# Queries, keys and values projected first, attention interleaved with the rest of the convolution projection

## The chip, the cores and the metric

The kernel runs on one core of a Trainium2 chip. The metric is the device time of one execution in microseconds (us), the median of several runs. The engines are called PE (TensorE, matrix products), DVE (VectorE), ACT (ScalarE), POOL (GpSimd) and SP (SyncE, which here only issues DMAs). Each follows its own instruction stream in order, and the streams meet at semaphores.

## The reference

The program is a two-layer block on 256 latent and 256 context tokens of width 1024, in float32. Only the first sub-layer of layer 0 is touched:

```python
def mixer_ab(h, hc, w_in, conv_w, sink, w_out, cos, sin, last):
    ...
    g_b, g_c, h_a, q, k, v = jnp.split(h @ w_in, AB_SPLITS, axis=-1)   # 3 x 512, 512, 128, 128 columns
    a_out = g_b * conv_centered(g_c * h_a, conv_w)                      # gated convolution, width 3
    q = apply_rope2d(heads(q, 8), cos, sin)
    k = apply_rope2d(heads(k, 2), cos, sin)
    # 8 query heads of 64, 2 key/value heads; a latent query reads latent keys within 128
    # positions and all 256 context keys; a context query reads the context keys only;
    # each head has a sink logit in its softmax
    att = windowed_attention(q, k, heads(v, 2), kc, vc, sink)
    y = jnp.concatenate([a_out, att], axis=-1) @ w_out
```

The same weights are applied to the context tokens (without the rotary step). A dense SwiGLU, a bidirectional state-space layer, a top-2-of-8 expert SwiGLU and a final norm follow; the change leaves them as they are.

## The kernel before, in words

Activations lie transposed, features on the 128 partitions and the 512 tokens (256 latent, 256 context) along the row. A big product is taken in three float32r products of halves: weights and activations are each split into a high part (ACT copies to float32r, `ACT.Copy`) and a low part (DVE subtracts), and `product` (L460 to L462) issues high x high, high x low, low x high. An output tile is 128 features by 512 tokens in one PSUM bank: 8 blocks of the inner dimension by 3 products, 24 matmuls of 128x512.

Weights come in units of 256 columns (two tiles). SP loads a unit into one of two raw buffers; ACT and DVE split it (the helper `ahead(n)` splits unit n + 2, `split`, L1030 on ACT and L1386 on DVE) into one of two pairs of buffers, once unit n has been used up. The input projection is units 0 to 8: before, `h_a` (units 0, 1), `g_c` (2, 3), `g_b` (4, 5), queries (6, 7), and unit 8 with the keys as one tile and the values as 96 matmuls of 128x128, since values are wanted with tokens on partitions. Units 9 to 12 are the output projection.

ACT copies `h_a` and the queries, keys and values out of PSUM; DVE multiplies `g_c` in, runs the convolution (`conv`, L1430 and L1431) and multiplies `g_b` in. Meanwhile DVE computes the modulation vector of later layers row by row: `dot` (L1401) is one 128x1024 multiply with a sum, 48 of them in this stage, fed by POOL's DMAs (`ada_rows`, L1313); `IN_PACE` says how many follow each unit.

Then comes attention, alone. PE rotates four query tiles and the key tile by a matrix (L561), DVE applies cosine and sine (L1496 to L1498) and copies the keys for both halves of the partitions. 32 steps follow, one for each head and block of 128 query rows: PE makes scores (L576, float32, inner dimension 64; 512 keys for a latent block, 256 for a context block); DVE scales, adds a mask and finds the maximum (L1524 to L1530); ACT takes the exponential with its sum (L1080) and that of the sink; DVE adds, takes the reciprocal and multiplies the row by it (L1538 to L1540); PE transposes (L585), ACT copies the result from PSUM (L1091), and PE multiplies it with the values (L597). The steps are staggered by two or three. ACT and DVE run them as a loop over the two key heads, PE has them written out. After each key head ACT and DVE split the attention result into its halves (L1094, L1544). The output projection starts when all of that is done (`cat_lo`, `att_lo`), and is followed by the sums of squares (L439) for the next norm.

The order of all this is written out by hand in five functions, one for each engine: SP's loads from L342, PE's from L433, ACT's from L980, POOL's from L1301, DVE's from L1353.

## Time and profile before

| | |
|---|---|
| three timed runs | 2177.5, 2177.67, 2166.02 us; median 2177.5 |
| the profiled execution | 2181.01 us, of which its span (first to last instruction) is 2178.9 |
| PE busy | 2062.8 us, 95% of the span |
| DVE, ACT, POOL busy | 1535.0, 1119.5, 95.6 us |
| input projection | from 44.08 us |
| attention's own stretch | 150.49 to 271.87 us |
| output projection | from 271.87 us |
| mean granted clock of PE | 0.95 of full speed |

Times in the profile are microseconds from the start of the span. A float32 matmul leaves two records in the trace, a float32r matmul or a transpose one. The granted clock says at what share of 2.4 GHz PE's array was allowed to run: 1.00, or 0.50 for 1.2 GHz.

### The profile page before, as it was taken

The page shows a single profiled execution, that of the slowest core. Times are in us where ns is not written, and L with a number is a line of the kernel's source. Part 1 is how long each engine was busy: PE and PEld are TensorE (multiplying, and loading weights), DVE is VectorE, ACT ScalarE, POOL GpSimd, SP SyncE. Part 2 cuts the span into 40 slices and gives each one's busy share as a digit, 9 for nine tenths or more (in the row PEclk, how much of TensorE's full clock was granted, in tenths as well). Part 3 has the DMA queues.
Part 4 walks back from the last instruction along what each step waited for, and adds up shares of the span by engine and source line. Part 5 has one row for each costly group of instructions (what it writes and reads, how often), then busy time and mean ns, then how long its engine had stood idle before and what let it go on. Part 6 is the DMA issues. An engine that isn't in the chain of part 4 may idle for free.

```text
span 2178.9 us, 26353 instructions
## 1 busy us (share of the span) xinstructions
PE 2062.8 (95%) x9940; PEld 1679.6 (77%) x9940; DVE 1535.0 (70%) x1602; ACT 1119.5 (51%) x1128; POOL 95.6 (4%) x133
## 2 busy tenths in 40 slices
PE   5989899999899899969998999999999999999997
PEld 3864587888788798856798888888888888888886
DVE  4885626763265545556536989898997989798896
ACT  3223424222221533333436777777777777777774
POOL 0100000000011000033200000000000000000000
PEclk9995899999999889989998999999999999999998
DMA  8650023542366332310036999999999999999992
GB/s 323 205 196 0 1 97 126 184 153 96 111 237 205 105 102 78 97 58 1 1 133 226 367 367 359 349 355 373 359 364 337 364 368 357 350 351 368 363 375 94
DMA packets 245245, 487.83 MB, mean 224 GB/s; under 512 B 9105, under 2 KB 86033, under 8 KB 245009
## 3 DMA queue, kind: packets, MB, share of 16 engines
q1 hardware_dynamic: 233616, 444.36, 57.4%
q0 software_dynamic: 11520, 41.95, 5.5%
q8 instruction: 77, 1.26, 0.2%
q14 instruction: 32, 0.25, 0.0%
HBM read 485.23 MB, written 1.05 MB: 223 GB/s over the span
## 4 chain that ended last, share of the span: by engine, by line
PE 89%; DVE 5%; ACT 3%; issue 2%; DMA 1%; DVEq 0%; SPq 0%; ACTq 0%
PE psum L460 25%; PE psum L461 25%; PE psum L462 25%; PE psum L597 2%; PE psum L576 1%; PE psum L706 1%; PE psum L893 1%; PE psum L439 1%; PE psum L585 1%; PE psum L719 1%; PE psum L863 1%; ACT psum L1177 1%; ACT buffer L1015 1%; DMA buffer<-xT 1%; PE psum L877 1%
## 5 line engine op out<-in xcount | busy, mean ns | idle before, releaser
L1883 DVE TENSOR_TENSOR weight_lo<-buffer,weight_hi 128x2048 fp32r<-128x2048 f32 x336 | 767.9, 2290 | 116.3 <-ACT weight_hi L1254 115.8
L1254 ACT ACTIVATE weight_hi<-buffer 128x2048 fp32r<-128x2048 f32 x336 | 644.3, 1920 | 250.2 <-PE psum L462 250.2
L1386 DVE TENSOR_TENSOR dense_lo<-buffer,dense_hi 128x2048 fp32r<-128x2048 f32 x76 | 174.9, 2301 | 258.6 <-ACT dense_hi L1030 257.8
L460 PE MATMUL psum<-weight_hi,slots_hi 128*128 128x512 f32 x896 | 354.6, 396 | 1.6 <-issue 0.9
L462 PE MATMUL psum<-weight_hi,slots_lo 128*128 128x512 f32 x896 | 349.6, 390 | 0.0
L461 PE MATMUL psum<-weight_lo,slots_hi 128*128 128x512 f32 x896 | 348.8, 389 | 0.0
L1030 ACT ACTIVATE dense_hi<-buffer 128x2048 fp32r<-128x2048 f32 x76 | 145.4, 1913 | 344.8 <-PE psum L462 344.8
L460 PE MATMUL psum<-h_hi,dense_hi 128*128 128x512 f32 (+1 forms) x808 | 305.6, 378 | 17.0 <-DVE h_lo L1358 16.8
L461 PE MATMUL psum<-h_lo,dense_hi 128*128 128x512 f32 (+1 forms) x808 | 306.6, 379 | 0.0
L462 PE MATMUL psum<-h_hi,dense_lo 128*128 128x512 f32 (+1 forms) x808 | 304.7, 377 | 0.0
L460 PEld LDWEIGHTS psum<-weight_hi,slots_hi 128*128 128x128 f32 x896 | 168.3, 188 | 38.4 <-issue 2.7
L462 PEld LDWEIGHTS psum<-weight_hi,slots_lo 128*128 128x128 f32 x896 | 168.2, 188 | 36.1
L461 PEld LDWEIGHTS psum<-weight_lo,slots_hi 128*128 128x128 f32 x896 | 168.4, 188 | 33.3
L460 PEld LDWEIGHTS psum<-h_hi,dense_hi 128*128 128x128 f32 x808 | 155.9, 193 | 49.0 <-issue 14.7
L460 PE MATMUL psum<-weight_hi,hidden_hi 128*128 128x512 f32 x448 | 178.4, 398 | 0.0
L461 PE MATMUL psum<-weight_lo,hidden_hi 128*128 128x512 f32 x448 | 177.7, 397 | 0.0
L461 PEld LDWEIGHTS psum<-h_lo,dense_hi 128*128 128x128 f32 x808 | 155.7, 193 | 28.0
L462 PEld LDWEIGHTS psum<-h_hi,dense_lo 128*128 128x128 f32 x808 | 155.2, 192 | 27.2
L462 PE MATMUL psum<-weight_hi,hidden_lo 128*128 128x512 f32 x448 | 176.2, 393 | 0.0
L1401 DVE SCALAR_TENSOR_TENSOR buffer<-buffer,buffer 128x1024 f32<-128x1024 f32 x128 | 150.3, 1220 | 9.5 <-DMA buffer<-ada_rows 9.5
L462 PEld LDWEIGHTS psum<-weight_hi,hidden_lo 128*128 128x128 f32 x448 | 83.8, 187 | 21.3
L460 PEld LDWEIGHTS psum<-weight_hi,hidden_hi 128*128 128x128 f32 x448 | 84.2, 188 | 20.3
(258 smaller groups left out, 2487.7 us busy)
## 6 DMA issues: line engine op xcount, KB each, us to landing
buffer<-moe_w_gate SPq DMA_DIRECT2D x112, 1024.0 KB, 6.7
buffer<-moe_w_up SPq DMA_DIRECT2D x112, 1024.0 KB, 7.0
buffer<-moe_w_down SPq DMA_DIRECT2D x112, 1024.0 KB, 7.1
buffer<-ada_rows POOLq DMA_DIRECT2D x80, 512.0 KB, 4.7
buffer<-ssd_w_in SPq DMA_DIRECT2D x20, 1024.0 KB, 5.2
buffer<-ffn_w_gate SPq DMA_DIRECT2D x11, 1024.0 KB, 5.3
buffer<-ffn_w_up SPq DMA_DIRECT2D x11, 1024.0 KB, 5.2
buffer<-ab_w_in SPq DMA_DIRECT2D x9, 1024.0 KB, 5.2
```

The costliest lines, as they stand in the source:

```text
L439: last = pe.matmul(stats(b), HT[:, k, b * P:(b + 1) * P], ones[:, 0:1], start=k == 0, stop=k == KD - 1)
L460: pe.matmul(dst, wh, xh, start=start, stop=False)
L461: pe.matmul(dst, wh, xl, start=False, stop=False)
L462: return pe.matmul(dst, wl, xh, start=False, stop=stop)
L576: pe.matmul(psum[:, 4 + s % 2, k0:T], Q[lo:lo + HD, 2 * g + hh // 2, qb * P:(qb + 1) * P], KK[lo:lo + HD, g, k0:T], start=True, stop=True) ...
L585: last = pe.transpose(psum[:, (6, 2)[u % 2], kb * P:(kb + 1) * P], SS[:, u % 3, kb * P:(kb + 1) * P], ident)
L597: last = pe.matmul(psum[lo:lo + HD, hh // 2, qb * P:(qb + 1) * P], V[:, kb, bass.ds(g * HD, HD)], PTS[:, u % 2, kb * P:(kb + 1) * P], star ...
L1030: act.activation(DWH[r][:].rearrange("p k n -> p (k n)"), DRAW[r], ACT.Copy).then_inc(hi_done, 1)
L1254: act.activation(WH[u % PAIRS][:], raw[u % RAWS], ACT.Copy).then_inc(m_hi, 1)
L1386: dve.tensor_tensor(DWL[r][:].rearrange(flat), DRAW[r], DWH[r][:].rearrange(flat).bitcast(F32), ALU.subtract).then_inc(lo_done, 1)
L1401: dve.scalar_tensor_tensor(junk, tile, 1.0, CB[:, s, :], ALU.mult, ALU.mult, accum_out=modf[:, bass.ds(2 * (r + 16) + s + 8 * base, 1)]).t ...
L1883: dve.tensor_tensor(WL[u % PAIRS][:], raw[u % RAWS], WH[u % PAIRS][:].bitcast(F32), ALU.subtract)\
```

## The change

Order of the units: queries 0 and 1 come first, then unit 1 with keys and values, then queries 2 and 3. The 12 convolution tiles (6 to 17, each in four quarters of 6 matmuls, `conv_rows`) come behind: the first four tiles whole (`AHEAD` = 16 quarters), the other eight in quarters between the steps of attention (`FILL`), two to a step and at the last four places one.

Attention has 16 steps in place of 32, each of two blocks: an even step takes two heads of one latent query block (two score products of 512 keys on partitions 0 to 63 and 64 to 127), an odd step one head of both context blocks. The mask is no longer added by DVE but by PE, as a product of the identity with the mask's 128 columns that matter. DVE takes the maximum from PSUM (one instruction for both blocks); the scale goes into ACT's exponential, which also reads PSUM; the division by the sum is no pass over the scores any more: DVE writes a diagonal matrix of reciprocals (`DIA`), and PE multiplies the exponentials with it in float32 (`turned`), in place of the transposes. The result of a step is split into its halves at once (`values_low`). PE's place p in the list is: `turned(p-2)`, `scores(p)`, the convolution quarters, `weighted_values(p-2)`, and the places run from 0 to 17. ACT's and DVE's loops are written out.

The 48 `dot`s are spread further: 21 before the first maximum (7, 3, 3 and four times 2), one for each of the 16 places, and 11 in the output projection; the last vectors made of them (`MOD` 24 to 40, `gains`) come after the output projection's residual adds. The output projection's first two tiles are made side by side, block by block of the inner dimension, as the concatenated result comes in. The table of cosines, sines and masks is half as large and is loaded before unit 2. Some buffers move.

```diff
-IN_PACE = (7, 7, 3, 3, 6, 6, 7, 7, 2)
+AHEAD = 16
+FILL = (2,) * 14 + (1,) * 4
+FILL_DONE = [[t for t in range(6, 18) if AHEAD + sum(FILL[:p - 1]) < 4 * (t - 5) <= AHEAD + sum(FILL[:p])]
+             if p else [] for p in range(20)]
+LOWS = [[t % 2 + 2 * (t // 12) for t in FILL_DONE[p - 1] if t // 2 in (5, 8)] if p else [] for p in range(20)]
+SLOT_PACE = (1,) * 16 + (0,) * 4
+OUT_PACE = (2, 2, 2, 2, 2, 1, 0, 0)
...
-            starts = [2 * CONV_CH, 2 * CONV_CH + 256, CONV_CH, CONV_CH + 256, 0, 256,
-                      3 * CONV_CH, 3 * CONV_CH + 256, 3 * CONV_CH + 512]
+            starts = [3 * CONV_CH, 3 * CONV_CH + 512, 3 * CONV_CH + 256, 2 * CONV_CH, CONV_CH, 0,
+                      2 * CONV_CH + 256, CONV_CH + 256, 256]
             for n, c0 in enumerate(starts):
                 load(n, n % 2, rows(ab_in, c0), first=n < 2)
                 if n == 1:
                     sp.dma_start(CB, A["c_rows"].rearrange("p (s k) -> p s k", s=2)).then_inc(cb_in, 16)
-            sp.dma_start(ropec, A["rope"]).then_inc(rope_in, 16)
+                    sp.dma_start(ropec, A["rope"]).then_inc(rope_in, 16)
...
+            by_rows(0, 0, (0, 1), T, 0, (None, None))
+            pe.wait_ge(lo_done, 2)
...
+            rotate(0, 6, 1, 0)
+            rotate(1, 7, 2, 0)
...
+            rotate(-1, 6, 3, 1)
+            project(2, 0, [4, 5], T, (None, None))
...
+            def conv_rows(c):
+
+                tile, r = 6 + c // 4, c % 4
+                n, t = tile // 2, tile % 2
+                if r == 0:
+                    if t == 0:
+                        pe.wait_ge(lo_done, n + 1)
+                    pe.wait_ge(*((qkv_done, 1 + t), (ha_done, 1 + t), (gc_done, 1 + t), (gb_done, 1 + t),
+                                 (ha_done, 3 + t), (gc_done, 3 + t))[n - 3])
+                for k in (2 * r, 2 * r + 1):
+                    last = product(psum[:, t, :], DWH[n % 2][:, k, t * P:(t + 1) * P], DWL[n % 2][:, k, t * P:(t + 1) * P],
+                                   HTH[:, k, :], HTL[:, k, :], k == 0, k == KD - 1)
+                if r == 3:
+                    last.then_inc(tile_done, 1)
+
+            def scores(p):
+
+                g, j, c, i = p // 8, p // 4 % 2, p % 2, p // 2 % 2
+                pe.wait_ge(rope_done, (3, 3, 4, 5)[2 * g + j])
+                pe.wait_ge(kk_ready, 1)
+                pe.wait_ge(qkv_done, 4 + p if p < 2 else 6)
+                if p >= 2:
+                    pe.wait_ge(exp_ready, p - 1)
+                if c == 0:
+                    for h in range(2):
+                        pe.matmul(psum[:, 2 + h, :], Q[h * HD:h * HD + HD, 2 * g + j, i * P:(i + 1) * P],
+                                  KK[h * HD:h * HD + HD, g, :], start=True, stop=False)
+                    for h in range(2):
+                        last = pe.matmul(psum[:, 2 + h, (1 - i) * P:(2 - i) * P], ident, smask[:, i, :],
+                                         start=False, stop=True)
+                else:
+                    for b in range(2):
+                        last = pe.matmul(psum[:, 4, b * L:(b + 1) * L],
+                                         Q[i * HD:i * HD + HD, 2 * g + j, L + b * P:L + (b + 1) * P],
+                                         KK[i * HD:i * HD + HD, g, L:T], start=True, stop=True)
+                last.then_inc(sc_ready, 1)
+
+            def turned(p):
+
+                c = p % 2
+                pe.wait_ge(pn_ready, p + 1)
+                if p:
+                    pe.wait_ge(pt_copied, p)
+                nb = LB if c else TB
+                for h in range(2):
+                    for kb in range(nb):
+                        dst = psum[:, 5 + h, kb * P:(kb + 1) * P] if c == 0 else \
+                            psum[:, 5, (2 * h + kb) * P:(2 * h + kb + 1) * P]
+                        last = pe.matmul(dst, SS[c][:, h, kb * P:(kb + 1) * P], DIA[:, c, h, :], start=True, stop=True)
+                last.then_inc(pt_ready, 1)
+
+            def weighted_values(p):
+
+                g, c, i = p // 8, p % 2, p // 2 % 2
+                pe.wait_ge(pt_copied, p + 1)
+                if p:
+                    pe.wait_ge(att_lo, p)
+                nb = LB if c else TB
+                for h in range(2):
+                    lo, qb = (i * HD, LB + h) if c else (h * HD, i)
+                    for kb in range(nb):
+                        last = pe.matmul(psum[lo:lo + HD, 7, qb * P:(qb + 1) * P],
+                                         V[:, TB - nb + kb, g * HD:(g + 1) * HD], PTS[c][:, h, kb * P:(kb + 1) * P],
+                                         start=kb == 0, stop=kb == nb - 1)
+                last.then_inc(pv_ready, 1)
+
+            rotate(2, 7, 5, 2)
+            for c in range(AHEAD):
+                conv_rows(c)
+                if c == 0:
+                    rotate(3, 6, 6, 3)
+            c = AHEAD
+            for p in range(18):
+                if p == 2:
+                    pe.wait_ge(rope_done, 5)
+                if p >= 2:
+                    turned(p - 2)
+                if p < 16:
+                    scores(p)
+                for m in range(FILL[p]):
+                    conv_rows(c)
+                    c += 1
+                    if p >= 2 and m == FILL[p] - 1:
+                        weighted_values(p - 2)
+
+            pe.wait_ge(lo_done, U_OUT + 1)
+            pe.wait_ge(exp_ready, 16)
+            for k in range(KD):
+                pe.wait_ge(*((cat_lo, k + 1) if k < 4 else (att_lo, 4 * (k - 4) + 4)))
+                for t in range(2):
+                    last = product(psum[:, 2 + t, :], DWH[1][:, k, t * P:(t + 1) * P], DWL[1][:, k, t * P:(t + 1) * P],
+                                   CATH[:, k, :], CATL[:, k, :], k == 0, k == KD - 1)
+                    if k == KD - 1:
+                        last.then_inc(tile_done, 1)
...
+            for p in range(20):
+                if 2 <= p < 18:
+                    u = p - 2
+                    act.wait_ge(pt_ready, u + 1)
+                    if u >= 2:
+                        act.wait_ge(pv_ready, u - 1)
+                    if u % 2 == 0:
+                        act.activation(PTS[0], psum[:, 5:7, :], ACT.Copy).then_inc(pt_copied, 1)
+                    else:
+                        act.activation(PTS[1].rearrange("p a b -> p (a b)"), psum[:, 5, :], ACT.Copy)\
+                           .then_inc(pt_copied, 1)
+                if p < 16:
+                    act.wait_ge(nm_ready, p + 1)
+                    c = p % 2
+                    for h in range(2):
+                        src = psum[:, 2 + h, :] if c == 0 else psum[:, 4, h * L:(h + 1) * L]
+                        act.activation(SS[c][:, h, :], src, ACT.Exp, scale=HD ** -0.5, bias=att_s[:, c, 1, h:h + 1],
+                                       accum_out=att_s[:, c, 3, h:h + 1])
+                    act.activation(att_s[:, c, 4, :], att_s[:, c, 2, :], ACT.Exp).then_inc(exp_ready, 1)
+                if 2 <= p < 18:
+                    u = p - 2
+                    rows, cols = slot_part(u)
+                    act.wait_ge(pv_ready, u + 1)
+                    act.activation(CATH[rows, 4 + u // 4, cols], psum[rows, 7, cols], ACT.Copy).then_inc(att_out, 1)
+                for tile in FILL_DONE[p]:
+                    conv_tile_out(tile)
+                    if tile % 2:
+                        ahead(tile // 2)
...
+            def maximum(p):
+
+                c, h0 = p % 2, 2 * (p // 4)
+                heads = slice(h0, h0 + 2) if c == 0 else slice(h0 + p // 2 % 2, h0 + p // 2 % 2 + 1)
+                dve.wait_ge(sc_ready, p + 1)
+                src = psum[:, 2:4, :] if c == 0 else psum[:, 4, :].rearrange("p (h k) -> p h k", h=2)
+                st.step(dve.reduce_max(att_s[:, c, 0, :], src, AX_X))
+                st.step(dve.scalar_tensor_tensor(att_s[:, c, 1, :], att_s[:, c, 0, :], -HD ** -0.5,
+                                                 nsink[:, heads].broadcast_to([P, 2]), ALU.mult, ALU.min))
+                dve.tensor_tensor(att_s[:, c, 2, :], att_s[:, c, 1, :], small("sink")[:, heads].broadcast_to([P, 2]),
+                                  ALU.add)\
+                   .then_inc(nm_ready, 1)
+
+            def shares(p):
+
+                c = p % 2
+                dve.wait_ge(exp_ready, p + 1)
+                st.step(dve.tensor_tensor(att_s[:, c, 5, :], att_s[:, c, 3, :], att_s[:, c, 4, :], ALU.add))
+                st.step(dve.reciprocal(att_s[:, c, 6, :], att_s[:, c, 5, :]))
+                if p >= 2:
+                    dve.wait_ge(pt_ready, p - 1)
+                dve.tensor_tensor(DIA[:, c, :, :], ident.unsqueeze(1).broadcast_to([P, 2, P]),
+                                  att_s[:, c, 6, :].unsqueeze(2).broadcast_to([P, 2, P]), ALU.mult).then_inc(pn_ready, 1)
+
+            def values_low(p):
+
+                rows, cols = slot_part(p)
+                dve.wait_ge(att_out, p + 1)
+                dve.tensor_tensor(CATL[rows, 4 + p // 4, cols], psum[rows, 7, cols],
+                                  CATH[rows, 4 + p // 4, cols].bitcast(F32), ALU.subtract).then_inc(att_lo, 1)
+
...
+            def conv_tile_out(tile):
+
+                kind, i = (tile // 2 - 3) % 3, tile % 2 + 2 * ((tile // 2 - 3) // 3)
+                if kind == 1:
+                    dve.wait_ge(tile_done, tile + 1)
+                    dve.wait_ge(ha_done, i + 1)
+                    dve.tensor_tensor(HA[:, i, :], psum[:, tile % 2, :], HA[:, i, :], ALU.mult).then_inc(gc_done, 1)
+                    dve.wait_ge(gc_done, i + 1)
+                    w = [small("ab_conv")[:, 4 * j + i:4 * j + i + 1] for j in range(3)]
+                    st.step(conv(CV4[:, i, :], HA[:, i, :], w, T))
+                elif kind == 2:
+                    dve.wait_ge(tile_done, tile + 1)
+                    dve.tensor_tensor(CV4[:, i, :], psum[:, tile % 2, :], CV4[:, i, :], ALU.mult).then_inc(gb_done, 1)
...
+            st.step(dve.tensor_scalar(nsink, small("sink"), -1.0, None, ALU.mult))
+            dot_rows(7)
+            ahead(0)
+            dve.wait_ge(rope_in, 16)
+            rope(0, 0, 6)
+            rope(1, 1, 7)
+            dot_rows(3)
+            ahead(1)
+            rope(-1, 2, 6)
+            dve.wait_ge(rope_done, 3)
             st.inc(dve.tensor_copy(KK[0:HD, 1, :], KK[HD:P, 0, :]))
             st.step(dve.tensor_copy(KK[HD:P, 1, :], KK[HD:P, 0, :]))
             dve.tensor_copy(KK[HD:P, 0, :], KK[0:HD, 0, :]).then_inc(kk_ready, 1)
+            dot_rows(3)
+            ahead(2)
+
+            rope(2, 3, 7)
+            rope(3, 4, 6)
+            for tile in range(6, 10):
+                conv_tile_out(tile)
+                if tile % 2:
+                    ahead(tile // 2)
+                dot_rows(2)
+            for p in range(20):
+                if 3 <= p < 19:
+                    values_low(p - 3)
+                if p < 16:
+                    maximum(p)
+                if 1 <= p < 17:
+                    shares(p - 1)
+                for tile in FILL_DONE[p]:
+                    conv_tile_out(tile)
+                for i in LOWS[p]:
+                    conv_low(i)
+                for tile in FILL_DONE[p]:
+                    if tile % 2:
+                        ahead(tile // 2)
+                dot_rows(SLOT_PACE[p])
+
+            dve.wait_ge(row_used, done["dots"])
+            assert done["dots"] >= 16
+            st.step(biased(0, 16, 24, 2, MOD[:, 0, 16:24, :]))
             for k in range(KD):
                 dve.wait_ge(tile_done, 2 * U_OUT + k + 1)
                 residual(0, 0, k, psum[:, (2 * U_OUT + k) % 4, :], 2).then_inc(abo_added, 1)
                 if k % 2 and k < 7:
                     ahead(U_OUT + k // 2)
+                dot_rows(OUT_PACE[k])
+            assert done["dots"] == 2 * ROWS_IN
+            dve.wait_ge(row_used, 2 * ROWS_IN)
+            st.step(biased(0, 24, 40, 2, MOD[:, 0, 24:40, :]))
+            gains(0, 1, 2).then_inc(mod_ready, 1)
```

## Rows read from the trace of the kernel before

**Rows 1.** The page's busy times, of the whole span.
```profile
span 2178.9 us, 26353 instructions
PE 2062.8 (95%) x9940; PEld 1679.6 (77%) x9940; DVE 1535.0 (70%) x1602; ACT 1119.5 (51%) x1128; POOL 95.6 (4%) x133
```

**Rows 2.** The page's granted clock, tenths, in 40 equal slices of 54.5 us.
```profile
PEclk9995899999999889989998999999999999999998
```

**Rows 3.** Stretches A:B and their length, busy us (instructions) by engine, clock, DMA share, GB/s.
```profile
60.00:150.00 90.00, 90.00 (x439) 75.08 (x438) 82.77 (x120) 17.27 (x14) 10.54 (x20) 1.00 0.66 219
150.50:172.16 21.66, 9.25 (x18) 3.90 (x18) 18.33 (x39) 7.56 (x13) 0.00 (x0) 0.63 0.14 49
172.16:223.86 51.70, 51.70 (x151) 29.21 (x151) 27.65 (x87) 17.91 (x58) 0.00 (x0) 0.50 0.00 0
238.00:270.00 32.00, 29.07 (x153) 16.91 (x152) 24.10 (x75) 16.34 (x51) 0.00 (x0) 1.00 0.00 1
272.10:275.50 3.40, 3.40 (x10) 2.60 (x10) 0.00 (x0) 0.00 (x0) 0.00 (x0) 0.54 0.00 0
270.17:320.94 50.77, 49.07 (x228) 41.03 (x227) 14.37 (x19) 10.09 (x11) 2.08 (x4) 0.97 0.31 104
```

**Rows 4.** PE's timeline: start, length, line, operation, count, idle before; where each stage begins.
```profile
44.08 0.77 PE L460 MATMUL psum<-h_hi,dense_hi 128*128 128x512 f32 x1 [5.54 <-DVE h_lo L1358]
...
139.82 0.22 PE L460 MATMUL psum<-dense_hi,h_hi 128*128 128x128 f32 x1
...
150.49 1.08 PE L561 MATMUL psum<-buffer,buffer 128*128 128x256 f32 x4
...
271.87 0.47 PE L460 MATMUL psum<-mixed_hi,dense_hi 128*128 128x512 f32 x1 [1.70 <-issue]
```

**Rows 5.** Groups by line and shape, 40 to 320 us: busy us, mean ns, idle before.
```profile
L1401 DVE SCALAR_TENSOR_TENSOR buffer<-buffer,buffer 128x1024 f32<-128x1024 f32 x48 | 56.0, 1220 | 0.1
...
L1386 DVE TENSOR_TENSOR dense_lo<-buffer,dense_hi 128x2048 fp32r<-128x2048 f32 x14 | 32.1, 2290 | 18.0 <-ACT dense_hi L1030 18.0
...
L1030 ACT ACTIVATE dense_hi<-buffer 128x2048 fp32r<-128x2048 f32 x13 | 24.9, 1914 | 93.0 <-PE psum L462 93.0
...
L1080 ACT ACTIVATE buffer<-buffer,buffer 128x512 f32<-128x512 f32 x16 | 11.5, 722 | 48.9 <-DVE buffer L1530 48.9
...
L1529 DVE TENSOR_REDUCE buffer<-buffer 128x1 f32<-128x512 f32 x16 | 11.0, 686 | 0.5
...
L1530 DVE TENSOR_SCALAR buffer<-buffer,buffer 128x1 f32<-128x1 f32 x32 | 6.8, 214 | 2.1 <-DVE buffer L1529 1.3
...
L1539 DVE RECIPROCAL buffer<-buffer 128x1 f32<-128x1 f32 x32 | 5.3, 164 | 1.1
...
L1430 DVE SCALAR_TENSOR_TENSOR buffer<-buffer,buffer,buffer 128x510 f32<-128x510 f32 x4 | 3.0, 750 | 0.1
...
L1498 DVE TENSOR_TENSOR buffer<-buffer,buffer 128x256 f32<-128x256 f32 x5 | 2.1, 426 | 0.2
```

**Rows 6.** PE's timeline, columns as in Rows 4: float32 products back to back.
```profile
227.01 1.98 PE L576 MATMUL psum<-buffer,buffer 64*128 64x512 f32 x4
...
1003.87 2.03 PE L706 MATMUL psum<-buffer,buffer 128*128 128x128 f32 x16
1005.74 0.39 PE L752 MATMUL psum<-buffer,buffer 128*128 128x128 f32 x2
...
1006.50 0.66 PE L758 MATMUL psum<-buffer,buffer 128*64 128x128 f32 x8
1007.09 0.49 PE L752 MATMUL psum<-buffer,buffer 128*128 128x128 f32 x2
```

**Rows 7.** The chain of waits in order of time: start, length, engine and line.
```profile
154.90 2.38 DVE buffer L1401 x4
...
165.53 2.50 DVE mixed_lo L1507 x4
...
206.51 1.90 PE psum L597 x8
...
249.07 1.02 PE psum L597 x8
```

249 lines of the change are left out of this document (67 added, 182 removed).

## The prediction

> **What bounds the kernel now.** I read the page's busy times first: PE is busy 95% of the span [rows 1], so a change is worth what it takes off PE's path. The clock row [rows 2] has a hole at the fourth and fifth slice. The stretches [rows 3] take that hole apart: while the input is projected PE is busy for all of 90 us at full clock and DVE for 82.8; from 150.5 to 172.16 PE works 9.25 us of 21.66; from 172.16 to 223.86 attention keeps it busy, but at half clock; from 238 to 270 it has full clock and 29.07 busy us of 32. The timeline [rows 4] gives the borders: projection from 44.08, rotations from 150.49, output projection from 271.87. Attention alone holds the path for 121.4 us, and its own PE work, as worked out below, is about 70 us at full clock. The rest is half clock and waiting for DVE and ACT.
>
> **What the change does to PE's stream, at full clock.** Projection: the same matmuls in another order. 17 tiles took 139.82 - 44.08 = 95.7 us [rows 4], 5.63 a tile, 1.4 a quarter. The five rotations now stand between its tiles and cost 5 x 0.54 = 2.7 us (x4 records in 1.08 are two [rows 4]); they fill no gap, so all count.
>
> Attention, float32: eight products of 128x128 took 1005.74 - 1003.87 = 1.87 us, 0.23 each [rows 6]; two of 64x512 took 1.98 with their tail, 1.9 without it [rows 6]. The 256-wide one I price like a rotation, 0.54. An even step is 8 products with the diagonal, 2 with the mask, 8 with the values (18 x 0.23 = 4.2) and two score products (1.9): 6.1 us. An odd step is 4 + 4 small (1.9) and two scores (1.1): 3.0. Eight of each: 72.5 us. The old transposes left one record each; the products that replace them two, which is in the 0.23.
>
> The even step's two score products lie on partitions 0 to 63 and 64 to 127 and stand side by side. No row shows row halves together, so this saving is bounded: nothing at one end, 0.95 us a step (7.6) at the other. The nearest row is of column halves: four value products that alternate between output halves took 1007.09 - 1006.50 = 0.59 us [rows 6], four in one half 1.02 [rows 7], 42% less. I take that: 0.8 a step, 6.4, and 66.1 us remain. The Trainium skill ("TensorE: Matmul & The Clock Gate", Why this matters for your kernels) says that small products in distinct row groups run concurrently; by it alone the saving would be the whole 7.6.
>
> **The waits that come in.** An even place of PE's list lasts 5.3 + 2.8 (two quarters), an odd one 3.0 + 2.8. DVE's prices: maximum over 1024 elements 2 x 0.69 less one start-up, 1.2, plus two small ones of 0.21 [rows 5], 1.8 with the steps between; for the odd step 1.2; `shares` (sum, reciprocal 0.16, 256 elements 0.43 [rows 5]) 1.0 with steps; a split 2.29, a dot 1.22 [rows 5]; a convolution tile 3.0 (two of 0.75 [rows 5] and two more); `values_low` 0.25.
> - Opening. Place 0 starts at 150.49 - 8 x 5.63 + 2.7 = 108.2, when tile 9 is done. Queued on DVE ahead of the first maximum are that tile's convolution 3.0, a split 2.3, two dots 2.4; then maximum 1.8, dot 1.2, maximum 1.2, shares 1.0: `turned(0)` may start at 121.1. PE arrives at 108.2 + 1.6 + 2.8 + 1.1 + 2.8 = 116.5 (1.6: scores and mask). Wait 4.6.
> - Places 4, 8 and 12 carry a weight split. ACT begins its half (1.91 [rows 5]) only after it has copied the values that PE makes last in that place, 0.4, and in two of three cases a tile, 0.6; DVE stands waiting for it, and behind it are queued split 2.3, dot 1.2, `values_low` 0.25, maximum 1.2, shares 1.0. Counted from the place's end that is 8.8 us (8.2 in the third); PE's next place is 5.8 long. Waits 3.0 + 3.0 + 2.4 = 8.4, part of them ahead of `weighted_values`, which waits for `values_low`.
> - In the other places DVE needs 4.0 us after the even scores (1.8 + 1.0 + 1.2) while PE has 2.8 + 1.85; in place 10, with a convolution, 7.0, and the odd place absorbs it. ACT (two exponentials of 0.72 [rows 5] and a copy) stays under 5 us of each place. DVE's total up to the output projection is about 135 us of 175 (37 dots 45, 9 splits 21, 16 steps 44, convolution 18, rotary step 7), ACT's less: neither is a bound, only their order counts. Cost nothing; if the cover of PE's quarters were gone (the last places have one each) about 1 us a place would show.
> - Closing. The last convolution tile ends at T, PE goes on to the values and begins the output at T + 0.9; its fourth block (T + 5.1) needs tile 17's low half. On DVE that stands behind `values_low`, the multiply, and a split whose ACT half starts at T + 3.4: ready at T + 8.3. Wait 3.2.
>
> **What is removed.** 150.49 to 271.87 as a whole: the 7 us idle ahead of `rope`, the half-clock stretch, the loop's fill and drain. The final dots and vectors leave the path, 2.38 us of dots and 2.50 of low halves on the chain [rows 7]: the dots go beside PE's tiles; in the output projection DVE has residuals 1.0, two dots 2.4 and half a split 1.1 against 5.5 us of a tile, and the late `gains` (0.4) lie under the sums and the root that the norm waits for. The same loads in the same number; SP's queue only has the table ahead of unit 2, and DMA was busy 0.66 in that stage [rows 3]. POOL's next rows wait for a tile that comes one tile later; they are first used after the next norm. The output projection lost about 1.6 us to 3.4 us at 0.54 clock at its start [rows 3]; the new one comes straight off dense work.
>
> **The sum.** Output starts at 150.49 + 2.7 + 66.1 + 4.6 + 8.4 = 232.3 in place of 271.87: -39.6. Closing +3.2, that clock loss -1.6: -38.0. Then the clock. After a mere 1.70 us idle [rows 4] with thin work before it, PE was at half [rows 3]; dense float32r work had it back after 3.4 us, while attention's own products did not bring it back in 51.7 us [rows 3]. The new list has five waits of 2.4 to 4.6 us, and after each come float32 products, then the quarters. Bounds: 0, and 5 x 5 us (a place's float32 part at half and some of the quarters). I take two of them at 4: +8. **-30.0 us.** 2181.0 - 30.0 = 2151.0; that execution lies 3.5 above the median of 2177.5, so 2147.5: I say **2148**.
>
> **The rivals.**
> A. The waits do not touch the clock. For it: from 238 to 270 it held with 2.9 us idle in 32 [rows 3]. 2177.5 - 38.0 = 2140. Chance 0.17.
> B. Every wait costs the clock (20 in place of 8) and the score halves take turns (6.4 back): -30.0 + 12 + 6.4 = -11.6, 2166; the first alone 2160. For it: the fall at 272. Against it: a place is one third dense work, attention before had none. Chance 0.26. The Trainium skill (same page, HAM oscillation) warns of this: bursts of matmuls with waits between them put the clock back each time. The trace agrees for single falls; by that rule alone the time is 2160.
> C. Slower. At `turned(0)` the clock falls and does not come back: the list runs at half as 172 to 224 did. Price: a group of value products took 1.90 at half against 1.02 [rows 7], 1.86 times. 66.1 + 32 x 1.4 = 111 us of work grow by 95, which swallow the 13 us of waits: -38 + 82 = +44, 2222. It turns slower once 38 / 0.86 = 44 us of that work run at half. For it: 51.7 us in that state with PE busy throughout [rows 3]. Against it: the quarters are what raised the clock at 272. Chance 0.07. The skill (same page, PE-mode transpose) says that transposes don't count as busy for the gate; the change has none left in attention, and by that C would be out. No row separates transposes from the rest.
> The forecast, with waits and clock near what I took: 0.50, own range 2138 to 2158.
>
> **Range and chances.** The range goes from below A (no waits in the split places either, 2132) to above B (2168). One per cent, about what a measurement can tell, is 22 us: faster means below 2155.7. The forecast gives 0.42 of that, A 0.17, B 0.05: 0.64. Slower is C and a little: 0.08. Within 1%: 0.28.
>
> **What would show it.** Output projection's first L460 near 232 after span start; granted clock near 0.9 from 108 to 232; PE idle groups of 2 to 5 us ahead of the products with `DIA` at places 2, 6, 10 and 14, released by DVE; 64x512 pairs that start together; about 3 us idle near the fourth block of the output. The prediction is wrong if PE waits in most places, if DVE or ACT runs without pause there, if the first stage ends well away from 108, or if any later stage changes its length.

## The result, and the profile after

| | before | after |
|---|---|---|
| median of 6 runs each, on the same chip | 2171.89 us (2165.7 to 2178.44) | 2148.84 us (2145.82 to 2151.73) |
| the profiled execution | 2181.01 us | 2145.82 us |
| its span | 2178.9 us | 2143.9 us |
| ratio of the medians | | 0.9894, 95% interval 0.9865 to 0.9923 |

The changed kernel is 1.1% faster. The page of the changed kernel (busy time of each engine, then the granted clock in 40 slices of the span):

```profile
span 2143.9 us, 26278 instructions
PE 2033.4 (95%) x10068; PEld 1674.8 (78%) x10068; DVE 1505.1 (70%) x1520; ACT 1114.0 (52%) x1107; POOL 95.9 (4%) x133
PEclk8999989999998989989988999999999999999998
```

PE is as full as before [rows 1], and 29 us less busy. The deep hole of the clock row [rows 2] is gone. The stretches of the new kernel (busy time and count of PE, weight load, DVE, ACT, POOL; granted clock; DMA share; GB/s):

```profile
108.57:235.64 127.07, 117.53 (x673) 89.35 (x673) 77.67 (x171) 49.77 (x121) 5.29 (x10) 0.96 0.22 75
121.50:126.80 5.30, 5.23 (x20) 3.99 (x20) 1.07 (x2) 1.36 (x4) 0.00 (x0) 0.50 0.27 94
...
235.64:287.61 51.97, 49.23 (x226) 40.78 (x226) 29.39 (x44) 12.43 (x13) 3.18 (x6) 0.97 0.44 142
```

The first row is attention with the convolution quarters between its steps, the third the output projection. Attention's work now sees a mean clock of 0.96 where it had 0.50 for 51.7 us [rows 3]. The middle row is one of two short falls inside the first. PE's own timeline shows the borders and the waits (start, duration, instruction; in brackets the idle time ahead and what ended it):

```profile
108.57 1.13 PE L602 MATMUL psum<-buffer,buffer 64*128 64x512 f32 x4
...
121.57 3.75 PE L625 MATMUL psum<-buffer,buffer 128*128 128x128 f32 x16 [4.38 <-DVE buffer L1582]
125.25 1.94 PE L602 MATMUL psum<-buffer,buffer 64*128 64x512 f32 x4
...
138.21 2.05 PE L625 MATMUL psum<-buffer,buffer 128*128 128x128 f32 x16
140.19 1.13 PE L602 MATMUL psum<-buffer,buffer 64*128 64x512 f32 x4
...
144.67 1.58 PE L638 MATMUL psum<-buffer,buffer 128*64 128x128 f32 x16
...
152.70 1.06 PE L638 MATMUL psum<-buffer,buffer 128*64 128x128 f32 x8 [1.31 <-DVE mixed_lo L1589]
...
154.33 3.62 PE L625 MATMUL psum<-buffer,buffer 128*128 128x128 f32 x16 [0.57 <-DVE buffer L1582]
...
235.64 0.50 PE L478 MATMUL psum<-mixed_hi,dense_hi 128*128 128x512 f32 x1
...
242.76 0.63 PE L478 MATMUL psum<-mixed_hi,dense_hi 128*128 128x512 f32 x1 [2.74 <-DVE mixed_lo L1595]
```

Place 0 starts at 108.57, the output projection at 235.64 in place of 271.87 [rows 4]. The eight products with the diagonal (x16 records) take 2.05 us when nothing disturbs them, as at 138.21, and 3.75 and 3.62 behind a wait: that is the clock. The two score products of 64x512 (x4 records) take 1.13 us as a group, both together, with the next instruction 1.06 us after their start.

The input projection began at 43.01. From there to the output projection the stage took 192.6 us (before 227.8); the output projection up to the sums of squares 52.0 (before 48.9); the rest of the program 1856.3 (before 1858.1). So the pair of profiled executions differs by -1.1 at the start, -35.2, +3.1 and -1.8: -35.0 us of span. The medians differ by 23.05. The forecast had been made against that same execution of before, and the first question is how typical it was.

The waits are DVE's doing, and its timeline, with ACT's row, shows the queues that stood in front:

```profile
112.45 2.29 DVE L1462 TENSOR_TENSOR dense_lo<-buffer,dense_hi 128x2048 fp32r<-128x2048 f32 x1
114.66 1.22 DVE L1477 SCALAR_TENSOR_TENSOR buffer<-buffer,buffer 128x1024 f32<-128x1024 f32 x1
...
116.95 1.22 DVE L1567 TENSOR_REDUCE buffer<-psum 128x2 f32<-128x1024 f32 x1
...
121.00 0.42 DVE L1582 TENSOR_TENSOR buffer<-buffer,buffer 128x256 f32<-128x256 f32 x1
...
146.98 1.90 ACT L1096 ACTIVATE dense_hi<-buffer 128x2048 fp32r<-128x2048 f32 x1
...
148.92 2.29 DVE L1462 TENSOR_TENSOR dense_lo<-buffer,dense_hi 128x2048 fp32r<-128x2048 f32 x1 [3.97 <-ACT dense_hi L1096]
151.13 1.22 DVE L1477 SCALAR_TENSOR_TENSOR buffer<-buffer,buffer 128x1024 f32<-128x1024 f32 x1
...
152.27 0.29 DVE L1589 TENSOR_TENSOR mixed_lo<-psum,mixed_hi 128x128 fp32r<-128x128 f32 x1
```

At the opening a weight split (L1462) and two dots (L1477) run before the first maximum (L1567), and the diagonal is ready at 121.4, after PE has come for it. In place 4 DVE stands idle for 3.97 us because ACT's half of the split begins only at 146.98; behind it are its own half, a dot and `mixed_lo`, for which PE waits.

### The profile page after: what moved, and what is told of

It reads as the page before. It is cut to its first block, busy times and chain, and to the rows that moved or that the text cites. A ratio compares the mean times of both kernels' runs of the same rounds, so it can differ in the third digit from the quotient of the medians.

```text
span 2143.9 us, 26278 instructions
## 1 busy us (share of the span) xinstructions
PE 2033.4 (95%) x10068; PEld 1674.8 (78%) x10068; DVE 1505.1 (70%) x1520; ACT 1114.0 (52%) x1107; POOL 95.9 (4%) x133
## 3 DMA queue, kind: packets, MB, share of 16 engines
HBM read 484.84 MB, written 1.05 MB: 227 GB/s over the span
## 4 chain that ended last, share of the span: by engine, by line
PE 88%; DVE 5%; ACT 3%; issue 2%; DMA 1%; SPq 0%; DVEq 0%; ACTq 0%
PE psum L478 25%; PE psum L479 25%; PE psum L480 25%; PE psum L772 1%; PE psum L625 1%; PE psum L959 1%; PE psum L457 1%; ACT dense_hi L1096 1%; PE psum L785 1%; PE psum L638 1%; DVE dense_lo L1462 1%; ACT psum L1253 1%; PE psum L929 1%; DMA buffer<-xT 1%; PE psum L943 1%
## 5 line engine op out<-in xcount | busy, mean ns | idle before, releaser
L1462 DVE TENSOR_TENSOR dense_lo<-buffer,dense_hi 128x2048 fp32r<-128x2048 f32 x76 | 174.9, 2302 | 272.1 <-ACT dense_hi L1096 271.4
L1477 DVE SCALAR_TENSOR_TENSOR buffer<-buffer,buffer 128x1024 f32<-128x1024 f32 x128 | 151.5, 1220 | 8.6 <-DMA buffer<-ada_rows 8.4
```

The lines of the kernel that those rows point to most:

```text
L1462: dve.tensor_tensor(DWL[r][:].rearrange(flat), DRAW[r], DWH[r][:].rearrange(flat).bitcast(F32), ALU.subtract).then_inc(lo_done, 1)
L1477: dve.scalar_tensor_tensor(junk, tile, 1.0, CB[:, s, :], ALU.mult, ALU.mult, accum_out=modf[:, bass.ds(2 * (r + 16) + s + 8 * base, 1)]).t ...
```

## The experiments

They ran in later rounds, each beside new runs of the kernel before, and each ratio below is to those. The medians of before were 2178.02 us (7 runs, beside `x_alone` and `x_sep`), 2176.49 (17 runs, beside `x_before_mm`, `x_after`, `x_three` and `x_four`) and 2177.89 (7 runs, beside `x_alone_tr`, `x_open`, `x_places` and `x_close`). The first of these rounds was on another chip than the last two.

### Two more executions of the kernel before

No edit. The profiled execution of before had 68.3 us in a row at half clock; is that what the kernel does, or what that execution did?

> The kernel before once more, one look. Its timed runs came out near 2166 or near 2178 us, and the execution in the profile was 2181. Theory: the two groups differ in how long attention ran at half clock (68 us of it in the profile shown); a look near 2166 should then have an attention stretch some 12 us shorter, with full clock in part of 172 to 224 us. Rival: the difference lies in other stages, and every look has the same half-clock stretch, about 121 us from the first rotation to the output projection.

> A second look at the kernel before, with the same two theories as the first. If both looks give the same attention length to 1 us but times 10 us apart, the rival holds.

They took 2167.42 and 2165.17 us. The same stretch of both, the stretches at one level of the clock, and the start of the output projection, `before_look_a` first:

```profile
172.50:224.00 51.50, 46.17 (x183) 26.39 (x184) 34.38 (x106) 24.36 (x74) 0.00 (x0) 0.77 0.00 0
...
194.00:220.00 26.00, 22.47 (x114) 12.60 (x112) 19.87 (x58) 13.86 (x39) 0.00 (x0) 1.00 0.00 1
```

```profile
261.02 0.47 PE L460 MATMUL psum<-mixed_hi,dense_hi 128*128 128x512 f32 x1 [1.70 <-issue]
```

Then `before_look_b`:

```profile
155.00:179.00 24.00, 14.08 (x31) 7.28 (x32) 20.23 (x50) 6.97 (x18) 0.00 (x0) 0.50 0.13 44
179.00:216.00 37.00, 31.43 (x158) 17.53 (x156) 28.64 (x85) 19.41 (x57) 0.00 (x0) 1.00 0.00 1
...
172.50:224.00 51.50, 44.73 (x197) 25.77 (x198) 36.45 (x113) 26.06 (x78) 0.00 (x0) 0.86 0.00 0
```

```profile
261.47 0.47 PE L460 MATMUL psum<-mixed_hi,dense_hi 128*128 128x512 f32 x1 [1.70 <-issue]
```

The clock of the stretch was 0.77 and 0.86, where the prediction's row had 0.50 all through. In detail: half clock from 156.0 to 193.5 and 220.8 to 227.7 in the first, from 155.0 to 178.9 and 216.5 to 236.9 in the second, from 156.2 to 224.4 and 231.2 to 238.1 in the execution of the prediction. In all, attention ran at half clock for 44.4 us in each of these two and 75.1 in the third. The output projection starts 10.9 and 10.4 us earlier than in [rows 4]. So one program has a stretch whose length differs from execution to execution. The prediction's base was an execution of the long kind, and the two here happened to be of the short kind. How often each comes can only be read from the times: over all 37 runs of before they lie between 2162 and 2194 us, with a median of 2177.2, and where the clock is on record (31 runs) the fastest had a mean granted clock of 0.963 and the slowest of 0.940. That goes with the stretch as the cause of the spread, but only three of these executions have a trace.

### Attention in its new steps, but alone

`x_alone`: all convolution tiles first, and the dots with them, nothing between the steps.

```
-AHEAD = 16
-FILL = (2,) * 14 + (1,) * 4
+AHEAD = 48
+FILL = (0,) * 18
...
-                for m in range(FILL[p]):
-                    conv_rows(c)
-                    ...
+                if p >= 2:
+                    weighted_values(p - 2)
```

> The changed kernel with all twelve convolution tiles ahead of attention (AHEAD 48, no quarters between the steps) and their dots with them: 16 steps, the diagonal in place of the transposes, but attention alone again. Theory: the gain comes from filling PE's waits, which also keeps the clock. Alone, PE has a first wait of 3 to 5 us at turned(0), the clock falls and thin float32 work does not bring it back: the places take some 115 us where their work is 66, the output projection starts near 270, and the time is 2170 to 2185. Rival: the gain comes from the steps themselves (half as many handovers, two score products together): the places take 70 to 78 us, the output projection starts 5 us around where it does with the filling, and the time stays at 2145 to 2155.

Measured: 2154.05 us (2152.86 to 2155.95), ratio 0.9894 (0.9823 to 0.9965). Its stretches, and its timeline:

```profile
152.69:165.93 13.24, 2.83 (x13) 1.52 (x13) 9.78 (x19) 6.24 (x13) 0.53 (x1) 0.68 0.53 181
165.93:171.00 5.07, 5.07 (x20) 3.97 (x20) 0.00 (x0) 1.03 (x2) 0.00 (x0) 0.50 0.00 0
171.00:248.12 77.12, 62.61 (x450) 48.39 (x449) 33.13 (x102) 34.12 (x100) 0.00 (x0) 1.00 0.00 1
```

```profile
165.93 3.76 PE L625 MATMUL psum<-buffer,buffer 128*128 128x128 f32 x16 [10.41 <-DVE buffer L1579]
...
178.71 2.05 PE L625 MATMUL psum<-buffer,buffer 128*128 128x128 f32 x16 [0.89 <-DVE buffer L1579]
...
189.02 2.05 PE L625 MATMUL psum<-buffer,buffer 128*128 128x128 f32 x16 [0.89 <-DVE buffer L1579]
```

The wait at `turned(0)` is 10.41 us now, the clock falls, and yet it is back at 171.0, after 5 us, and stays at 1.00 for the remaining 77 us, with waits of 0.9 us in nearly every place. There is no convolution work there at all. So the filling is not what brings back or keeps the clock; the new steps do without it. The theory put on record for this run (2170 to 2185 us) is refuted. Its rival had the time right (2145 to 2155), but not how it comes about: the places take 95.4 us, not 70 to 78, of which 23.1 are waits for the diagonal (10.41, and 14 of about 0.9); PE is busy for 70.5. Two places come round in 10.31 us (178.71 to 189.02).

### Is it the kind of product?

The old steps used PE's transpose, the new ones products. Both directions were tried. `x_before_mm` is before with its transposes written as products:

```
-    last = pe.transpose(psum[...], SS[...], ident)
+    last = pe.matmul(psum[...], SS[...], ident, start=True, stop=True)
```

> The kernel before with its 96 transposes written as plain float32 products with the identity (two records each, 0.25 us in place of 0.15), nothing else. Why did attention alone, in its new steps, have the clock back after 14 us, where the old steps stayed at half for 24 to 68 us? Theory: transposes do not bring the clock back, full products do. Then the half-clock stretch after the first rotations is at most 15 us in the profile, and against up to 10 us more of PE work the time is 2150 to 2165. Rival: what matters is the waits or the phase, not the kind of product: half clock for 24 us or more as before, and 2170 to 2185.

`x_alone_tr` is `x_alone` the other way round, transposes in place of the products with the diagonal; the division by the sums is thereby left out of its result.

```
-    last = pe.matmul(dst, SS[c][...], DIA[:, c, h, :], start=True, stop=True)
+    last = pe.transpose(dst, SS[c][...], ident)
```

> Attention alone in its new 16 steps, but turned by plain transposes (one record each, so the shares are left out of the result); the products with the diagonal are gone, all else as in the kernel with attention alone. Plain products in the old steps did not shorten the half clock (31 and 14 us of it); is it the new steps' products with the diagonal that had it back 5 us after the wait? Theory: yes, 24 full products a pair of places are what makes the new steps dense. Then the half clock lasts 20 us or more, the output projection starts after 252 and the runs spread over 8 us or more, around 2160. Rival: no, it is the fewer and wider steps (two heads at once, 1024 elements between handovers), and the clock is back within 10 us of the wait again, output's start at or before 248, runs within 4 us of each other at 2145 to 2154.

`x_before_mm`: 2174.76 us (2169.38 to 2182.32), ratio 1.0005 (0.9982 to 1.0028), half clock from 155.2 to 185.9 and 223.4 to 237.1:

```profile
172.50:224.00 51.50, 45.69 (x224) 30.63 (x224) 33.10 (x101) 23.14 (x69) 0.00 (x0) 0.86 0.00 1
172.50:185.00 12.50, 11.09 (x36) 7.93 (x37) 6.26 (x22) 3.89 (x13) 0.00 (x0) 0.50 0.00 0
```

`x_alone_tr`: 2146.14 us (2145.85 to 2147.79), ratio 0.9858 (0.9803 to 0.9914):

```profile
167.07:171.00 3.93, 3.93 (x13) 2.10 (x13) 0.00 (x0) 1.02 (x1) 0.00 (x0) 0.50 0.00 0
171.00:236.99 65.99, 51.46 (x363) 36.99 (x361) 33.14 (x102) 33.36 (x100) 0.00 (x0) 1.00 0.00 1
```

Products in the old steps still leave the clock at half for 30.7 us (second row: 0.50 in a stretch where they alone run). Transposes in the new steps get it back 3.9 us after the wait and keep it. So the new steps need no products for it, and products alone don't spare the old steps the half clock. That the kind plays no part in the old steps is not shown. The products are dearer: a transpose takes 0.13 us at full clock (eight in 1.03, at 177.79 in `x_alone_tr`), a product 0.25 (eight in 1.98, at 178.71 in `x_alone`), 11 us more for the 96 of them. With the same 44.4 us of half clock, PE was busy for 100.2 us from the first rotation to the output projection of `x_before_mm`, against 88.7 and 88.9 in the two executions of before, and the stretch is 10.3 to 10.7 us longer (121.6 against 110.9 and 111.3). Yet the ratio is 1.0005, so over all runs about as much came back. The mean granted clock of its ten runs is 0.959 where the 17 of before had 0.954; products may shorten the half clock in the mean.

The Trainium skill ("TensorE: Matmul & The Clock Gate", Part 4: PE-mode transpose) says that a transpose doesn't count as busy for the clock gate in the way a matmul does. `x_alone_tr` speaks against that as a reason why the new steps get the clock back (eight transposes in 1.94 us, two score products, and it is back); `x_before_mm`, by the paragraph above, does not decide it for the old ones.

What `x_alone` and `x_alone_tr` have in common is the new attention as a whole: 16 wider steps in place of 32 narrow ones, the mask on PE, fewer passes on DVE. These were not tried one by one. `x_alone_tr` is also 8 us below `x_alone`, in medians taken on two chips: two places take 8.86 us in place of 10.31, the 1.4 us that the cheaper transposes of two places save. The waits are the same in both, 23.1 us for DVE's diagonal, which `x_alone_tr` still waits for.

### The two score products apart

`x_sep`: the mask product is put between them, so that they no longer stand side by side.

```
     for h in range(2): score product of head h
-    for h in range(2): mask product of head h
+        mask product of head h
```

> The changed kernel with the mask product put between the two score products of an even step, so that the two no longer stand side by side. Theory: on partitions 0 to 63 and 64 to 127 they run together (1.06 us for both); apart they take turns, 0.9 us more in each of 8 steps, +7 us, output projection's start 6 to 7 us later. Rival: a product of inner dimension 64 simply takes half the time, wherever it stands: no difference above 1 us.

Measured: 2153.74 us (2151.88 to 2158.41), ratio 0.9899 (0.9827 to 0.9971), span 2150.6 against 2143.9.

```profile
206.28 1.12 PE L602 MATMUL psum<-buffer,buffer 64*128 64x512 f32 x2
207.33 0.49 PE L604 MATMUL psum<-buffer,buffer 128*128 128x128 f32 x2
207.75 1.12 PE L602 MATMUL psum<-buffer,buffer 64*128 64x512 f32 x2
```

Apart, each takes 1.12 us with its tail and 1.05 without (206.28 to 207.33); side by side both took 1.06. The eight pairs are worth 6.7 us of span and about 5 of time (2153.74 against 2148.84, not measured side by side); the theory on record had said 7, with the output projection 6 to 7 us later, and it is 6.5 (242.16). The Trainium skill ("TensorE: Matmul & The Clock Gate", Why this matters for your kernels) says that small-K products placed in distinct row groups run concurrently; the trace agrees, two in the 1.06 us of one. It also shows that this is lost when a product of the whole array stands between them in the list.

### The waits, one at a time

`x_open` moves one weight split and DVE's dots out of the opening:

```
-SLOT_PACE = (1,) * 16 + (0,) * 4
+SLOT_PACE = (0, 0, 1, 2) + (1, 1, 1, 2) * 3 + (0,) * 4
...
-                if tile % 2:
-                    ahead(tile // 2)
-                dot_rows(2)
+                if tile == 7:
+                    ahead(3)
+                if tile < 9:
+                    dot_rows(2)
...
                 # after the first shares
+                if p == 1:
+                    ahead(4)
```

`x_places` lets ACT do its half of a split before it waits for the place's values:

```
+                for tile in FILL_DONE[p]:
+                    if tile % 2 and p < 18:
+                        ahead(tile // 2)
+                    conv_tile_out(tile)
+                    ...
                 # wait for the values, copy them
-                for tile in FILL_DONE[p]:
-                    conv_tile_out(tile)
-                    if tile % 2:
-                        ahead(tile // 2)
```

`x_close` has DVE make the low half of the last convolution tile before its last attention work:

```
-                for i in LOWS[p]:
+                for i in (3,) if p == 18 else LOWS[p] if p < 19 else ():
```

> The changed kernel with the opening reordered alone: unit 6's split behind the first shares, four dots spread later. The 4.4 us wait at turned(0) goes and with it the half clock behind it (1.3 to 2.5 us): 5.5 to 7 us off, 2142 to 2144. If the wait only moves to the next place, under 2 us.

> The changed kernel with ACT's half of a split ahead of the copy of the values at places 4, 8 and 12, alone. Waits of 1.9, 1.9 and 1.4 us and one fall of the clock go: 5 to 8 us off, 2141 to 2144. If the order on DVE still holds PE up (split, dot, values_low, maximum, shares), under 2 us.

> The changed kernel with tile 17's low half ahead of the last split, alone. The 2.7 us wait in the output projection and 1.7 us of half clock behind it go: 4 to 4.5 us off, 2144 to 2146. If the second output unit then waits for its split, nothing.

PE's waits between 100 and 290 us (who waited, for whom; us in total, times, longest), for `x_open`, `x_places` and `x_close` in turn:

```profile
PE psum L638 <- DVE mixed_lo L1589: 3.5, 3, 1.3
PE psum L478 <- DVE mixed_lo L1595: 2.7, 1, 2.7
PE psum L625 <- DVE buffer L1582: 1.7, 3, 0.6
```

```profile
PE psum L625 <- DVE buffer L1584: 4.4, 1, 4.4
PE psum L478 <- DVE mixed_lo L1597: 2.7, 1, 2.7
```

```profile
PE psum L625 <- DVE buffer L1582: 6.1, 4, 4.4
PE psum L638 <- DVE mixed_lo L1589: 3.5, 3, 1.3
```

Each edit takes away its own wait and leaves the others as they were.

| | median us (range) | ratio, interval | stage, first tile to sums | against after's 243.5 |
|---|---|---|---|---|
| `x_open` | 2139.49 (2134.68 to 2142.62) | 0.9822, 0.9764 to 0.9879 | 234.7 | -8.8 |
| `x_places` | 2145.18 (2140.38 to 2145.9) | 0.9853, 0.9798 to 0.9909 | 238.1 | -5.4 |
| `x_close` | 2142.75 (2139.79 to 2145.82) | 0.9846, 0.9789 to 0.9902 | 238.1 | -5.4 |

243.5 is the mean of 244.6 and 242.3, the stage in the profiled execution of the changed kernel and in that of `x_after`, below. The whole program varies by some us elsewhere (the rest took 1854 to 1863 us in the executions profiled), so the stage is the better measure, though each is of one execution. The waits alone are 4.4, 5.2 and 2.7 us. The opening returns about twice its wait: the clock fall behind it goes too, and in this execution no split place had a fall either. The closing also returns more than its wait; the split places return about theirs. By the median `x_open` and `x_close` gained more than was expected (2142 to 2144, 2144 to 2146) and `x_places` a little less (2141 to 2144); the mechanism of each is borne out, the prices only roughly. The three sum to 19.6 us in the stage.

### All three together

`x_after` is the changed kernel again, beside the next two; `x_three` has all three edits.

> The changed kernel again, beside the next two on the same chip: 2145 to 2152, the three waits and the opening and closing ones where its profile had them.

> The changed kernel with DVE and ACT put in another order at the five waits: the split of unit 6 behind the first shares and the last four dots spread over places 3, 7, 11, 15; ACT's half of a split ahead of the copy of the values at places 4, 8, 12; tile 17's low half ahead of the last split. Theory: the waits (4.4, three of 1.4 to 1.9, 2.7 us) come from what is queued on DVE, as forecast, and each costs clock besides: output's start 11 to 16 us earlier, its closing wait gone, time 2128 to 2136. Rival: something else ends last right behind (ACT's exponentials, the copies), and less than 5 us come: 2141 to 2149.

`x_after`: 2148.98 us (2147.56 to 2150.2), ratio 0.9885 (0.9853 to 0.9918), with the same waits in the same places. `x_three`: **2129.89 us** (2128.62 to 2131.3), ratio 0.9798 (0.9766 to 0.9831). Its stretches:

```profile
109.00:222.50 113.50, 113.34 (x674) 86.03 (x672) 78.11 (x173) 49.39 (x121) 5.28 (x10) 1.00 0.26 85
222.51:269.85 47.34, 47.34 (x225) 39.72 (x225) 29.48 (x44) 12.43 (x13) 3.17 (x6) 1.00 0.46 156
```

PE is busy 113.34 of 113.50 us, and the clock is 1.00 throughout, float32 products and all. The waits of the changed kernel came to 12.3 us and their clock falls to about 5.7, 18.0 together; `x_three` is 19.1 us below `x_after`, 17.2 in the stage (243.5 to 226.3).

### Value products that alternate between output halves

`x_four`: `x_three`, with the eight value products of an even step issued in turn to the two column halves (the two heads) in place of four and four.

```
-                for h in range(2):
-                    for kb in range(nb):
+                for m in range(2 * nb):
+                    kb, h = (m % nb, m // nb) if c else (m // 2, m % 2)
```

> The same, and the value products of an even step alternate between the two output halves. Theory: halves run together when adjacent (two score products took 1.06 us together), so the eight products fall from 1.51 to about 1.0 us, 4 us in all, 2124 to 2132. Rival: PE overlaps the two halves in the old order already (1.51 is less than eight times 0.25), and the rest does not come: within 1 us of the kernel with the three reorderings.

Measured: 2128.85 us (2126.92 to 2131.23), ratio 0.9795 (0.9762 to 0.9828). Two groups of its timeline:

```profile
172.30 2.05 PE L625 MATMUL psum<-buffer,buffer 128*128 128x128 f32 x16 [0.49 <-DVE buffer L1585]
...
205.31 1.09 PE L639 MATMUL psum<-buffer,buffer 128*64 128x128 f32 x16
```

The eight take 1.09 us with their tail (1.58 in the changed kernel, at 144.67). That is 0.5 us in each of eight steps, and a median 1.0 lower, inside the ranges of both: PE now comes early enough for waits of 0.49 to 0.56 us at the three split places to come back, as at 172.30. The start of the output projection moved by 3.4 us (222.51 to 219.08), of which 0.9 is an earlier start of the input projection. The theory on record expected 4 us in the time; that is not shown. `x_three` and `x_four` beat both kernels, by 2.0% against before.

## Why the prediction came out as it did

The time forecast was 2148, the measured 2148.84. That sum holds some steps that were right, and misses that offset one another; how close the number came is in part luck.

**Start of place 0.** Forecast 108.2, measured 108.57. Right, the 5.63 us a tile [rows 4] and five rotations.

**Opening wait.** Forecast 4.6, measured 4.38, by the queue that was named. Right.

**PE's own work.** Even steps took 5.0 us (forecast 5.3), odd ones 3.17 (3.0). The score pair took 1.06 where the forecast took 1.1 from the row of column halves [rows 6]: the whole saving was there, and `x_sep` shows that it hangs on standing side by side. The eight value products took 1.51 in place of 1.85, four and four in two halves with some overlap. But the places together held 113.4 us of work (127.1 less 9.5 of waits and 4.1 of clock; in `x_three`, almost without waits, 113.1 from 109.37 to 222.51) against 110.9 forecast (66.1 and 32 quarters of 1.4). An odd place took 6.16 us where 5.8 was forecast: 0.2 from the step, 0.2 from the two quarters, which between float32 products take 2.95 to 2.99 us and not 2.8. One place of `x_three` shows where that comes from:

```profile
177.89 0.48 PE L478 MATMUL psum<-h_hi,dense_hi 128*128 128x512 f32 x1
178.20 0.39 PE L479 MATMUL psum<-h_lo,dense_hi 128*128 128x512 f32 x1
178.43 0.40 PE L480 MATMUL psum<-h_hi,dense_lo 128*128 128x512 f32 x1
...
180.52 0.39 PE L480 MATMUL psum<-h_hi,dense_lo 128*128 128x512 f32 x1
180.84 1.58 PE L638 MATMUL psum<-buffer,buffer 128*64 128x128 f32 x16
```

From one start to the next it is 0.23 us inside the quarters, 0.31 after the first and 0.32 before the float32 products: 0.09 us for each change, two a place. The work term was 2.5 us too small.

**Split places.** Forecast 3.0 + 3.0 + 2.4 = 8.4, measured (1.31 + 0.57) + (1.28 + 0.57) + (0.86 + 0.57) = 5.2. The mechanism was as told, ACT's half held back behind the values; the size was not. DVE's maximum and shares of the odd step took 1.8 us where 2.2 was counted, PE's next place 6.16 where 5.8 was, and both count against the wait at each place.

**Closing wait.** Forecast 3.2, measured 2.74. Right.

**The clock.** Forecast: two of the five waits cost 4 us each, 8. Measured: three falls, at 120.0 to 126.8, 154.2 to 157.6 and 242.9 to 246.3, which cost about 2.5, 1.6 and 1.6 us, 5.7 together (the group at 121.57 took 3.75 in place of 2.05, the next 1.94 in place of 1.13; the one at 154.33 took 3.62; the products from 242.76 on followed each other at 0.43 us in place of 0.23, eight times). More falls than forecast, each cheaper. Which of the split places has one varies: here place 4, in `x_after` place 8 (182.8 to 186.1), in `x_open` none. The Trainium skill (same page, HAM oscillation) has the clock put back by each wait between bursts, and by that rule alone the time was to be 2160. Three of the five waits did that, and the clock was back after 6.8, 3.4 and 3.4 us, so the rule's direction held in part and its price did not.

**Start of the output projection.** The text gave 232.3, measured 235.64. That figure carried none of the sum's 8 us of clock. From it: +0.4 start, +2.5 work, -3.4 waits, +4.1 clock of the two falls ahead of it, 235.9.

**The base.** This step missed. The prediction took "150.49 to 271.87 as a whole", the half-clock stretch in it, as what is removed, and gave that as one figure from one execution. It is a range: in the two other executions of before the stretch is 10.4 to 10.9 us shorter. Against them the stage up to the sums shrinks from 264.8 to 243.5, 21 us; against the execution of the prediction it shrinks by 32 to 34. The forecast difference of 29.5 came out 6.5 too large. But much of that is how six runs of before fell: three near 2166 and three near 2178, with their median, 2171.9, in the gap between. In the later rounds the medians were 2178.0, 2176.5 and 2177.9, and beside the second the changed kernel (`x_after`) was 27.5 us faster. By these the 3.5 us taken off for the median was sound and the difference 2 us too large.

**Why the time fits.** For the profiled pair the sum said 2151.0, and 2145.8 was measured: waits, closing, opening and clock were 3.2 + 0.5 + 0.2 + 2.3 = 6.2 us too dear, work and start 2.9 too cheap, and the rest of the program was 1.8 shorter. Then 3.5 was taken off to come to a median, while the new kernel's median lies 3.0 above its profiled execution. An error of 5.2 us one way and one of 6.5 the other leave 1.3. That they cancel is luck; that each is no larger is owed to the terms of the new kernel's stream, which had been priced to a few microseconds.

**The reason given for the clock.** Against rival C stood "the quarters are what raised the clock at 272", and before it "attention's own products did not bring it back in 51.7 us". `x_alone` refutes both as reasons: attention's products in 16 steps bring it back in 5 us without any quarter. And the two other executions show that even the old steps bring it back, after 24 or 37.5 us. The gain is mostly that of the steps: `x_alone` is 24 us below the median of before beside it, the filling adds 5 by the medians (2154.05 to 2148.98, on two chips; the ratios, 0.9894 and 0.9885, don't tell them apart). In the stage `x_alone` (252.8) lies 12 us below the short executions of before (264.8) and 24 below the long one, its wait of 10.4 included; the filling adds 9.3 (to 243.5). It could have added 26.5 (226.3 in `x_three`) if DVE's and ACT's order had gone with it. Whether an order without the wait of 10.4 us would do much the same for `x_alone` was not tried.

**The rivals.** A had waits without falls: not so, there were three. B had score halves that take turns and every wait dear: not so. C did not come. DVE was busy for 77.67 of the 127.07 us, ACT for 49.77, neither a bound, as said; the later stages kept their length.

**Open.** Why the old narrow steps leave the clock at half for 24, 37.5 or 68 us in executions of one program. Products in place of the transposes don't remove it (30.7 and 13.7 us in `x_before_mm`), though they may shorten it. That the new attention avoids it is shown (`x_alone`, `x_alone_tr`, one trace of each, with timed runs that spread over 3 and 2 us where before spreads over 32), not which of its properties does it.

## What to carry to other kernels

Look at more than one execution of the kernel before when a granted clock below 1.00 holds a term of the sum: a half-clock stretch can differ by tens of microseconds between executions, and the term is then a range. When PE's list is interleaved, follow the other engines' queues to the first instruction that each place needs: here a split, some dots and a copy in the wrong order cost 19 of the 47 us that were to be had (2176.5 to 2129.9), and three small reorderings gave them back. A wait of PE can cost more than its own length: three of the five here brought 1.6 to 2.5 us of half clock besides.

## What the runs showed of the hardware

- The length of a half-clock stretch is not fixed by the program: 68.3, 37.5 and 23.9 us in three executions of one kernel (`before`, `before_look_a`, `before_look_b`).
- Two float32 products of 64x512 on different halves of the partitions take 1.06 us together when adjacent in PE's list (`after`), 1.05 each when a 128x128 product stands between them (`x_sep`).
- Eight value products of 128x64 take 1.09 us when they alternate between column halves (`x_four`), 1.58 in groups of four (`after`).
- A change between float32r and float32 products costs PE 0.08 to 0.09 us each way (`x_three`: 0.31 and 0.32 us from start to start, where 0.23 is usual).
- Eight float32 transposes of 128x128 take 1.03 us at full clock and 1.87 at half, start to start (`x_alone_tr`).
